# Entering the softmax factors through scaled identities in the turning matmuls

**Profiler page.** How to read it: one execution, slowest core, us unless ns; L and a number is a source line. 1 busy time by engine, 2 the same in 40 slices (tenths; PEclk the granted TensorE clock), 3 DMA queues, 4 the chain that set the end, 5 groups by cost and what they waited for, 6 DMA issues and landing times.

```text
span 770.9 us, 14663 instructions
## 1 busy us (share of the span) xinstructions
PE 719.6 (93%) x4733; PEld 347.6 (45%) x4733; DVE 443.4 (58%) x953; ACT 200.8 (26%) x529; POOL 105.3 (14%) x198
## 2 busy tenths in 40 slices
PE   6999999999999899999999997888897988899996
PEld 2465544454545356444543572434343452334542
DVE  5242650715531346999769708858768557645373
ACT  3020011101200202312241125534455335333200
POOL 0000000000000010101000665631746200000000
PEclk9999999999999999999999999999999979999998
DMA  8897979799898989996978739998999859985621
GB/s 312 231 310 207 326 251 345 260 390 307 306 343 289 353 301 368 336 359 232 394 247 276 238 114 282 329 311 290 262 318 308 290 188 367 386 288 186 267 116 57
DMA packets 131686, 218.57 MB, mean 284 GB/s; under 512 B 17617, under 2 KB 55738, under 8 KB 130394
## 3 DMA queue, kind: packets, MB, share of 16 engines
q1 hardware_dynamic: 109514, 191.07, 72.7%
q0 software_dynamic: 7456, 14.80, 5.8%
q10 hardware_dynamic: 14640, 11.77, 4.9%
HBM read 211.71 MB, written 10.04 MB: 288 GB/s over the span
## 4 chain that ended last, share of the span: by engine, by line
PE 58%; DVE 16%; issue 10%; DMA 6%; SPq 5%; POOLq 2%; POOL 1%; ACT 1%; DVEq 0%; ACTq 0%
PE banks L634 15%; PE banks L662 11%; PE banks L675 4%; PE banks L596 4%; PE banks L1043 4%; SPq L440 4%; PE banks L762 3%; PE banks L1164 3%; DVE att L1884 3%; DMA proj<-in_cmp_cache 3%; PE banks L939 2%; PE banks L981 2%; PE banks L957 2%; DMA ring<-in_dv_cache 1%; PE banks L615 1%
## 5 line engine op out<-in xcount | busy, mean ns | idle before, releaser
L662 PE MATMUL banks<-ring,xt 128*128 128x512 f32 (+1 forms) x320 | 129.5, 558 | 0.0
L634 PE MATMUL banks<-proj,wide 128*64 128x256 f32 x896 | 99.6, 383 | 1.1 <-DMA proj<-in_cmp_cache 1.1
L1401 ACT ACTIVATE wide<-banks,att 128x384 f32<-128x384 f32 (+3 forms) x128 | 66.3, 523 | 121.1 <-DVE att L1884 118.2
L662 PEld LDWEIGHTS banks<-ring,xt 128*128 128x128 f32 x320 | 59.2, 190 | 63.9 <-issue 61.2
L458 POOL DMA_DIRECT2D ring<-in_sel_cache x143 | 75.6, 529 | 46.3 <-issue 40.4
L634 PEld LDWEIGHTS banks<-proj,wide 128*64 128x64 f32 x896 | 64.2, 139 | 38.9 <-DMA proj<-in_cmp_cache 5.6
L762 PE MATMUL banks<-ring,small 128*32 128x512 f32 x512 | 69.7, 625 | 3.2 <-DMA ring<-in_dv_cache 2.4
L1614 DVE TENSOR_SCALAR small<-small 128x510 f32<-128x510 f32 x8 | 3.4, 426 | 114.8 <-ACT small L1235 99.7
L675 PE MATMUL banks<-ring,small 128*32 128x512 f32 x512 | 61.6, 599 | 3.6 <-DMA ring<-in_dk_cache 3.6
L1883 DVE TENSOR_TENSOR banks<-banks,consts 128x256 f32<-128x256 f32 x64 | 27.3, 427 | 52.2 <-PE banks L939 51.7
L939 PE MATMUL banks<-proj 64*128 64x384 f32 (+7 forms) x256 | 53.1, 493 | 4.4 <-ACT wide L1401 4.3
(11 more groups left out here) (371 smaller groups left out, 883.5 us busy)
## 6 DMA issues: line engine op xcount, KB each, us to landing
ring<-in_dk_cache SPq DMA_DIRECT2D x256, 256.0 KB, 5.8
ring<-in_dv_cache SPq DMA_DIRECT2D x256, 256.0 KB, 5.1
proj<-in_cmp_cache SPq DMA_DIRECT2D x144, 128.0 KB, 3.0
ring<-in_w_in SPq DMA_DIRECT2D x6, 2048.0 KB, 12.3
proj<-in_cmp_cache ACTq DMA_DIRECT2D x80, 128.0 KB, 5.2
ring<-in_sel_cache POOLq DMA_DIRECT2D x143, 32.0 KB, 5.5
ring<-in_cmp_cache SPq DMA_DIRECT2D x32, 128.0 KB, 3.5
ring<-in_w_out SPq DMA_DIRECT2D x2, 2048.0 KB, 10.8
```

The costliest lines, as they stand in the source:

```text
L634: last = mm(to, w1[:, kv, half, lp, :], rows[:, kv, g, lp, :, :, :], start=lp + half == 0, stop=lp == LP - 1 and half == 1, tile_position= ...
L662: last = mm(banks[:, 3 + n % 2, 0:width(c)], of, by, start=k == 0, stop=k == KC - 1)
L1401: last = A(e_slot(j, c)[:, 0:n], banks[:, 2 * (j % 2) + c, 0:n], ACT.Exp, bias=row_max[:, j % 4, c:c + 1], accum_out=row_sum[:, j % 4, c:c ...
```

**Timings so far.**

| what | value |
|---|---|
| median of 3 runs | 772.39 us (771.9 to 773.78) |
| the profiled execution | 772.8 us, span 770.9 us |
| TensorE busy | 719.6 us (93%) |
| VectorE busy | 443.4 us (58%) |
| ScalarE busy | 200.8 us (26%) |
| DMA queue 1, share of 16 engines | 72.7% |

**Computes.**

```python
def masked_softmax(s, mask):
    s = jnp.where(mask, s, NEG_INF)
    e = jnp.where(mask, jnp.exp(s - jnp.max(s, axis=-1, keepdims=True)), 0.0)
    return e / jnp.maximum(jnp.sum(e, axis=-1, keepdims=True), 1e-30)

def window_attend(q, k, v, qpos, kpos):          # the selected branch of the prompt has the same form
...
    p = masked_softmax(s, mask[None, :, None, None, :])
    return jnp.einsum('btgrs,bsgd->btgrd', p.astype(v.dtype), v)   # later times the gate g_n of the branch

def diff_attend(q, k, v, qpos, kpos, lam):
    s = jnp.einsum('bqhcd,bkhcd->bhcqk', q, k).astype(jnp.float32)
    p = masked_softmax(s, kpos[None, :] <= qpos[:, None])
    a = p[:, :, 0] - lam * p[:, :, 1]
    return jnp.einsum('bhqk,bkhv->bqhv', a.astype(v.dtype), v)
```

**Change tried.** The factors no longer multiply the exponentials. Before the turning, an engine writes a 128x128 identity scaled per row by the factor, into columns of `consts` that held the rotary table, and the turning multiplies the exponentials by that matrix in an ordinary matmul, where a transpose against the plain identity stood. For kinds 2 and 3 there are two scaled identities, one by ScalarE and one by VectorE. For kinds 0 and 1 ScalarE writes one, by the first factor, and VectorE adds the second map times the ratio of the factors to the first in one pass. The causal mask moves behind the rotary table so that the borrowed columns are adjacent.

```diff
@@ -59,10 +59,10 @@
     for t in range(TILES + 1):
         pos = np.arange(P) + P * t if t < TILES else np.full(P, PAST)
         rope += [rotary(pos, 8), rotary(pos, 4)]
+    q, k = np.arange(P)[:, None], np.arange(P)[None, :]
+    parts["causal"] = np.where(k <= q, 0.0, NEG)
     parts["rope"] = np.concatenate(rope, axis=1)
     parts["ropec"] = np.concatenate([rotary((np.arange(P) + P * n) * 16 + 31, 8) for n in range(2)], axis=1)
-    q, k = np.arange(P)[:, None], np.arange(P)[None, :]
-    parts["causal"] = np.where(k <= q, 0.0, NEG)
     n = np.arange(P_UNITS)[None, :]
     parts["cmp01"] = np.concatenate([((16 * n + 31 <= P * t + q) & (n < P_NCMP)) * 1.0 for t in range(TILES)], axis=1)
     parts["cmpneg"] = (parts["cmp01"] - 1.0) * -NEG
@@ -277,8 +277,14 @@
         new_z_exp = sample[:, 0:2048].rearrange("p (u n) -> p u n", u=2)[:, :, 0:512]
         row_max, row_sum = att[:, 0:8].rearrange("p (s c) -> p s c", c=2), att[:, 8:16].rearrange("p (s c) -> p s c", c=2)
         c_max, eps_col, out_norm = att[:, 16:48], att[:, 52:53], norm_w[:, KC:KC + 1]
+        row_inv, row_ratio = att[:, 16:24].rearrange("p (s c) -> p s c", c=2), att[:, 24:28]
         p_turned_n = xn[:, :].rearrange("p (c k n) -> p c k n", c=4, k=TILES)
         c_exp = proj[:, :, C_KVC:C_KVC + 256]
+
+        def row_diag(j, c):
+
+            at = CONST_COLS["rope"][0] + P * ((0, 1, 2, 4)[j % 4] + c)
+            return consts[:, at:at + P]
 
         def e_slot(j, c):
             at = 1024 * (j % 4) + 512 * c
@@ -410,10 +416,6 @@
         def copies_before(j, b):
 
             return 3 * (j // 4) + ((0, 1, 1, 2), (0, 0, 1, 2))[b][j % 4]
-
-        def nsa_rounds(j):
-
-            return 2 * (j // 4) + (0, 0, 1, 2)[j % 4]
 
         STEPS = {"sel_tensor": ("sel_scored", "sel_max_turned", "sel_max_back", "sel_summed", "sel_probs_turned", "sel_valued", "sel_out"),
                  "sel_vector": ("sel_placed", "sel_row_max", "sel_max_paired", "sel_max_neg", "sel_probs", "sel_probs_kept", "sel_values_kept", "sel_out_kept"),
@@ -944,8 +946,7 @@
 
                 r, tp, t, kind, n = duo(j)
                 pe.wait_ge(s("scaled"), j + 1)
-                if kind >= 2:
-                    pe.wait_ge(s("scaled_first"), nsa_rounds(j))
+                pe.wait_ge(s("row_diags"), j + 1)
                 if kind != 1 and copies_before(j, 0):
                     pe.wait_ge(s("b0_kept"), copies_before(j, 0))
                 if kind != 0 and copies_before(j, 1):
@@ -954,7 +955,8 @@
                     if kind < 2 and c == 1:
                         break
                     for k in range(t + 1):
-                        last = tr(banks[:, 4 + (kind if kind < 2 else c), P * k:P * k + P], e_slot(j, c)[:, P * k:P * k + P], ident)
+                        last = mm(banks[:, 4 + (kind if kind < 2 else c), P * k:P * k + P], e_slot(j, c)[:, P * k:P * k + P],
+                                  row_diag(j, c), start=True, stop=True)
                 last.then_inc(s("turned_p"), 1)
 
             def values(m):
@@ -1402,12 +1404,10 @@
                              accum_out=row_sum[:, j % 4, c:c + 1])
                 last.then_inc(s("exps"), 1)
 
-            def scale_first(j):
-
-                r, tp, t, kind, n = duo(j)
-                act.wait_ge(s("weighed"), nsa_rounds(j))
-                e0 = e_slot(j, 0)[:, 0:n]
-                A(e0, e0, ACT.Copy, scale=row_sum[:, j % 4, 0:1]).then_inc(s("scaled_first"), 1)
+            def first_diag(j):
+
+                act.wait_ge(s("weighed"), j + 1)
+                A(row_diag(j, 0), ident, ACT.Copy, scale=row_inv[:, j % 4, 0:1]).then_inc(s("row_diags"), 1)
 
             def keep_b0(j):
 
@@ -1447,8 +1447,8 @@
             for j in range(DUOS + 5):
                 if j < DUOS:
                     exps(j)
-                if 1 <= j < DUOS + 1 and (j - 1) % 4 >= 2:
-                    scale_first(j - 1)
+                if 1 <= j < DUOS + 1:
+                    first_diag(j - 1)
                 if 3 <= j < DUOS + 3 and j % 4 != 0:
                     keep_b0(j - 3)
                 if j >= 11 and j % 8 == 3:
@@ -1887,18 +1887,19 @@
 
                 r, tp, t, kind, n = duo(j)
                 dve.wait_ge(s("exps"), j + 1)
-                sums = row_sum[:, j % 4, :]
-                e0, e1 = e_slot(j, 0)[:, 0:n], e_slot(j, 1)[:, 0:n]
-                L(V.reciprocal(sums, sums))
+                sums, inv = row_sum[:, j % 4, :], row_inv[:, j % 4, :]
                 if kind < 2:
-                    V.tensor_scalar(e0, e0, sums[:, 0:1], None, ALU.mult)
-                    L(V.tensor_tensor(sums[:, 1:2], sums[:, 1:2], work[:, 158:159], ALU.mult))
-                    V.scalar_tensor_tensor(e0, e1, sums[:, 1:2], e0, ALU.mult, ALU.add).then_inc(s("scaled"), 1)
+                    V.reciprocal(inv, sums).then_inc(s("weighed"), 1)
+                    dve.wait_ge(s("weighed"), j + 1)
+                    ratio, e0, e1 = row_ratio[:, j % 4:j % 4 + 1], e_slot(j, 0)[:, 0:n], e_slot(j, 1)[:, 0:n]
+                    L(V.scalar_tensor_tensor(ratio, inv[:, 1:2], work[:, 158:159], sums[:, 0:1], ALU.mult, ALU.mult))
+                    V.scalar_tensor_tensor(e0, e1, ratio, e0, ALU.mult, ALU.add).then_inc(s("scaled"), 1)
                 else:
                     at = 8 * (kind - 1) + 2 * r
-                    V.tensor_tensor(sums, sums, gates[:, t, at:at + 2], ALU.mult).then_inc(s("weighed"), 1)
-                    dve.wait_ge(s("weighed"), nsa_rounds(j))
-                    V.tensor_scalar(e1, e1, sums[:, 1:2], None, ALU.mult).then_inc(s("scaled"), 1)
+                    L(V.reciprocal(inv, sums))
+                    V.tensor_tensor(inv, inv, gates[:, t, at:at + 2], ALU.mult).then_inc(s("weighed"), 1)
+                    dve.wait_ge(s("weighed"), j + 1)
+                    V.tensor_scalar(row_diag(j, 1), ident, inv[:, 1:2], None, ALU.mult).then_inc(s("scaled"), 1)
 
             def keep_b1(j):
 
```

**After the run.** New time over old: 1.0102, so slower.

| | before | after |
|---|---|---|
| median | 772.50 us (4 runs) | 780.34 us (4 runs, 778.96 to 784.51) |
| ratio to before | 1 | 1.0102, 95% interval 1.0064 to 1.0139 |
| span of the profiled execution | 770.9 us | 777.1 us |
| TensorE busy, matmul records | 719.6 us, 4733 | 745.9 us, 4973 |
| VectorE busy | 443.4 us | 434.3 us |

The kernel became slower by 1.0%, about 8 us, and the interval of the ratio lies wholly above 1. VectorE is 9.1 us lighter and ScalarE 4.6 us heavier. TensorE has exactly 240 matmul records more, one for each of the 240 turned blocks, and 26.3 us more busy time.

The account below looks back on a forecast made before the run. No single engine bounds the 64 rounds: VectorE leads the chain early, TensorE and value loads later. 5 us won, 4 us paid and a little from earlier slot release make about 1.5 us less: 771 us, range 764 to 779 us.

Parts of the forecast that it names:

- the price of an ordinary matmul block: Turning on TensorE: an ordinary 128-column matmul near 200 ns, 30 ns above the transpose for 240 blocks, 8 us busy.
- what VectorE gives: Scalings L1894 and L1901 in the 64 rounds: 15.5 us less busy time, about 5 us of it won.
- the earlier release of the four slots of exponentials: In the 64 rounds: the four exponential slots are released earlier, a little gained, with no size of its own.
- How much of TensorE's extra time is paid: TensorE in the 64 rounds: about half of 8 us extra busy time lies on the chain, 4 us back.
- Where it is paid: Second half of the rounds, where TensorE leads; value loads, 21% of the chain from 640 us, partly swallow it.
- The other side: Turning on TensorE: blocks 60 ns or more above transposes, 14 us busy, 779 us; slower by over 0.3% had 0.30.

Follow-up runs that it names:

- the first three experiments: Changed kernel with transposes back: 769.01 us; kernel before with ordinary matmuls, factors in place: 784.56 us; kernel before with each transpose issued twice: 780.09 us.

**Why the prediction was wrong.**

The time of 780.34 us is above the predicted range of 764 to 779 us. A kernel faster by about 1.5 us was forecast, and it became slower by about 8 us.

- **What failed: the price of an ordinary matmul block.** The prediction took its price for the new matmuls from ordinary matmuls elsewhere in the kernel. It read 114 ns for 64 columns and 475 ns for 512 columns from two groups of profile records with 64 records each, laid a line through them and came to about 200 ns for a block of 128 columns, 30 ns above the transpose, 8 us in all. But a record is not a matmul of the source. Those groups have 64 records for 32 matmuls written in the code (8 blocks for each of 4 outputs, and 32 pages of keys), while the transposes had 240 records for 240 written. An ordinary float32 matmul leaves two records with two weight loads here, a transpose one. The block costs 297 ns against 168 ns: TensorE's busy time on the turning went from 40.4 us to 71.2 us, by 30.8 us and not by 8. **This is the main cause of the slowdown:** with the factors left in place and only the 240 transposes replaced by ordinary matmuls against the plain identity, the kernel took 784.56 us, 1.56% (12.0 us) above before. With every transpose merely issued twice it took 780.09 us, 1.21% above before, so most of the price is that of a second record for each block. With the scaled identities written as in the change but the blocks turned by transposes, the kernel took 769.01 us, less than before.
- **The trap was visible before.** Counting the written matmuls of a neighbouring group against its "x64" would have given the factor of two, and the same line through twice 114 and twice 475 ns gives 331 ns for a block, against 297 ns measured. Two pages bear on it. The Trainium skill, "TensorE: Matmul & The Clock Gate", section "Terms", says that on trn2 matmuls and weight loads have a transpose mode that is four times faster for FP32. By the records here the advantage is 297 / 168 = 1.8 times a block: the direction agrees, the size does not. Part of both prices is a fixed part of each round: before, three blocks took 0.55 us and six took 0.85 us, so 0.10 us for each further block; after, they took 0.94 and 1.58 us, so 0.21 us, about twice as much. The Trainium skill, "FP8 and Floating Point Precision", section "TensorE Precision Notes", counts 4 passes through the array for true FP32; the trace shows two records for each matmul, and whether a record holds more than one pass no run here shows.
- **Counted too large: what VectorE gives.** The prediction counted 15.5 us less busy time on VectorE and 5 us of it in the time. The busy time fell by 9 to 10 us (from 443.4 to 434.3 us in the kernel after). Two terms were left out. The small product that forms the ratio of the factors takes 219 ns where the one before took 152, 2.1 us over 32 rounds. And neighbouring instructions overlap: at 640.74 us an in-place scaling took 0.35 us, and the next instruction began at 641.01, so removing it frees less than its duration. In the time, with transposes kept and the scaled identities written but not used, the kernel took 769.01 us, 0.45% or 3.5 us below before. That this kernel is faster is clear of noise. That VectorE's relief makes it so is not: its executions also had a higher granted clock of TensorE (0.987 against 0.982 on average), and at an equal clock the estimate is 1.2 us, with 1.5 us of uncertainty (the last section has the working). With ordinary matmuls in both kernels the difference by the route is 1.0156 - 1.0102 = 0.54%, 4.2 us, and not clear of noise.
- **A term that no run isolates.** The prediction added a little for the earlier release of the four slots of exponentials. No run here changes that alone, so its size stays unknown.
- **How much of TensorE's extra time is paid.** The prediction said about half, and this step was not far off. Where all blocks were replaced, 12.0 of 31.7 us were paid, 38%; where all transposes were doubled, 9.3 of 26.2 us, 36%. At an equal clock the estimates are 46% and 42%. The rest went into TensorE's idle time, which fell from 51.3 us to 31.2 us in the profiles of before and after. Among the waits that shrank are those directly before the turning (13.1 to 4.4 us, mostly for copies out of PSUM) and those before the matmuls with the cached values (3.2 to 0.0 us, mostly for their loads, which had 21.0% of the chain between 640 and 690 us before).
- **Where it is paid: not decided.** The prediction put it in the late rounds, where TensorE already led the chain. With only the last 32 rounds replaced the kernel lost 0.30% (2.3 us for 10.4 us of busy time), with only the first 32 replaced 0.60% (4.6 us for 20.5 us): the same share of 22%. At an equal clock the estimates are 49% late and 34% early, which leans the way of the prediction, with uncertainties that overlap. That early rounds pay as well is clear. There the row reduction on VectorE had 22.9% of the chain between 540 and 590 us before and 9.8% after, when the turning had 24.4%; TensorE had been busy for 42.4 of the 50 us from 550 us all the same.
- **The route of the factors is no cause of loss.** ScalarE's 64 scaled identities (25.4 us, in place of 17.9 us of full-width scalings) and the wait for them left the kernel with transposes faster than before, so neither explains any of the 8 us.
- **The other side was named, and its size was still low.** The prediction gave 779 us for blocks at 60 ns or more above the transpose. They were 129 ns above it, 31 us of busy time and not 14, and the time ended at 780.34 us. That 779 us comes so near is luck: the busy time was taken less than half as large, and the share of it that is paid was taken as most of it, where 38% was measured (46% as an estimate at an equal clock).
- **Still open.** The two halves cost 0.30% and 0.60%, the whole 1.56%. Most of that gap goes when the kernels are compared at an equal clock: 5.1 and 7.0 us against 14.6 us leave 2.5 us, with 2.8 us of uncertainty. Why the kernel before has the lowest granted clock of all is not explained.

**What to carry to other kernels.**

Before a duration from the profile is used for another operation, divide the group's records by the matmuls that the source writes: an ordinary float32 matmul had two records here, a transpose one, and a block of 128 by 128 cost 297 ns against 168 ns. Folding a scale into the turning by a diagonal matrix put an ordinary matmul where a transpose stood. It saved 9 to 10 us of busy time on VectorE, and the kernel with that saving alone was 3.5 us faster; it put 31 us on TensorE, and the kernel with that cost alone was 12 us slower. When one engine is busy for 93% of the span and another leads the chain for a stretch, the chain can turn to the first as soon as it gets more work, so its slack in that stretch has to be counted and not its place on the chain alone. Before a difference of a few tenths of a per cent is put down to an engine, compare the granted clocks of the executions on both sides.

**What the runs showed that was not expected.**

The granted clock of TensorE fell to its lower level (0.50 of 2.4 GHz, so 1.2 GHz) in the 64 rounds of the kernel before and of the kernel after, at different places: before between 620 and 630 us, after between about 646 and 661 us. (The kernel before has shorter dips too: 0.79 and 0.87 in the stretches from 590 us, 0.66 from 640 us, and one ahead of the rounds, in the first row below.) Four stretches of the kernel before and then four of the kernel after, 5 us each (columns: length, then busy us and count of TensorE, its weight loads, VectorE, ScalarE and GpSimd, then granted clock, DMA share, GB/s):

```profile
265.00:270.00 5.00, 2.73 (x20) 0.69 (x14) 2.22 (x7) 3.87 (x6) 0.00 (x0) 0.86 1.07 376
615.00:620.00 5.00, 2.67 (x22) 1.05 (x18) 4.63 (x16) 3.07 (x13) 0.00 (x0) 1.00 0.77 233
620.00:625.00 5.00, 4.84 (x26) 2.43 (x26) 3.56 (x14) 2.28 (x10) 0.00 (x0) 0.52 0.55 190
625.00:630.00 5.00, 4.06 (x133) 3.78 (x132) 1.08 (x4) 0.00 (x0) 0.00 (x0) 0.50 0.70 213
```

```profile
640.00:645.00 5.00, 3.21 (x25) 1.37 (x21) 3.96 (x8) 4.94 (x11) 0.00 (x0) 1.00 1.03 381
645.00:650.00 5.00, 4.94 (x23) 2.42 (x24) 3.60 (x11) 1.61 (x7) 0.00 (x0) 0.73 1.05 391
650.00:655.00 5.00, 4.94 (x19) 1.81 (x17) 2.63 (x10) 2.04 (x10) 0.00 (x0) 0.50 1.05 384
655.00:660.00 5.00, 5.00 (x22) 2.75 (x22) 2.68 (x7) 0.53 (x2) 0.00 (x0) 0.50 1.06 388
```

In the kernel before TensorE had been busy for 2.67 of the 5 us from 615 us, the stretch ahead of the fall, and in the kernel after for 3.21 of the 5 us from 640 us. The fall shows in the pace of the rounds: the kernel after gains 3.2 us on the one before between rounds 41 and 42, while the latter is at the low clock, and loses 5.5 us between rounds 47 and 50, while it is there itself. A comparison of single rounds is easily misled by it.

The clock also bears on the medians. Over the whole span the granted clock averaged 0.984 in the profiled execution of before and 0.989 in that of after. In the runs of the five experiments the executions of the kernel before had 0.982 on average and those of every changed kernel 0.987, the one with transposes kept included. An execution with a lower clock took longer, within the same kernel too: the 13 executions of before that stand beside the first three experiments run from 769.3 us at 0.989 to 777.9 us at 0.976. A straight line with one slope for all 70 executions, and a level of its own for each kernel and set of runs, gives 0.55 us more for each 0.001 of clock. With it the differences can be estimated at an equal clock (the last column; uncertainties are 95%):

| against the kernel before | difference of the means, us | estimate at an equal clock, us |
|---|---|---|
| scaled identities, transposes kept | -3.8 | -1.2 ± 1.5 |
| ordinary matmuls, factors in place | 12.2 | 14.6 ± 1.9 |
| every transpose twice | 8.3 | 11.1 ± 1.9 |
| ordinary matmuls in the last 32 rounds | 2.3 | 5.1 ± 1.4 |
| ordinary matmuls in the first 32 rounds | 4.2 | 7.0 ± 1.4 |

The main cause stands in either column. What changes is smaller: the gain of the factor route is no longer clear of zero, and by the line each changed kernel's higher clock goes with some 2.5 us less time, which the two halves have twice and the whole once. That is most of the gap between them. The profile with only the first 32 rounds replaced fits this: up to the reduction of round 32 its rounds took 4.7 us longer than before (129.4 against 124.7 us), and from there on, with the same instructions as before, 1.4 us less (119.4 against 120.8 us). The line ties time to clock and does not say which makes which, and no run sets the clock by itself.

The kernels also differ by about 3 us in when round 0 begins (465.7 us before, 462.9 us after), although nothing of the change acts there. In the kernel before TensorE waited 2.0 us for one load between 265 and 268 us, and the granted clock was 0.86 and 0.80 in the two stretches of 5 us from 265 us; in the kernel after it was 1.00 in both. The kernel with transposes kept began round 0 at 463.1 us, so 2.6 of the 3.8 us by which its profiled span is shorter than before lie ahead of the rounds, and 1.2 us in them. The rounds themselves, from the reduction of round 0 to that of round 63, became 7.8 us longer by the change (245.6 us against 253.4 us), which is nearer to the ratio of the timed runs than the 6.2 us between the two spans.
